# A new interleaving of the first third of a hybrid decoder layer on eight cores

### What is the reference?

```python
# D_MODEL 2048, SEQ 256, one layer; 64 SSM groups of 64 states; 16 heads, 4 key/value heads of 64
def reference(x, ...):
    h = rms_norm(x, attn_norm[l])
    proj = h @ w_in[l]
    u, q, kc, vc, ks_, vs_, kw, vw, gates = jnp.split(proj, IN_SPLITS, axis=-1)
    y_ssm = s5_glu(u, ...)            # diagonal complex states over time, then gelu, then a GLU
    y_nsa = nsa_mixer(q, kc, vc, ks_, vs_, kw, vw, gates, ...)
    x = x + jnp.concatenate([y_ssm, y_nsa], axis=-1) @ w_out[l]
    h = rms_norm(x, ffn_norm[l])
    x = x + swiglu(h, w_ffn_gate[l], w_ffn_up[l], w_ffn_down[l])
    return rms_norm(x, final_norm)

def s5_glu(u, ...):
    bu_re = jnp.einsum('blgh,gph->blgp', ug, bb_re)      # bb = f * b, f from the state's decay and step
    bu_im = jnp.einsum('blgh,gph->blgp', ug, bb_im)
    _, _, x_re, x_im = lax.associative_scan(..., (a_b_re, a_b_im, bu_re, bu_im), axis=1)
    y = einsum(x_re, c_re) - einsum(x_im, c_im) + d * ug
    y = jax.nn.gelu(y.reshape(B_, L_, D_SSM))
    ab = y @ w_glu.astype(jnp.float32) + b_glu.astype(jnp.float32)
    a, b = jnp.split(ab, 2, axis=-1)
    return (a * jax.nn.sigmoid(b)).astype(u.dtype)
```

### What does the change do?

The slots of the stream, the order of pieces on all engines, some homes in SBUF and a few operations change; the matrix work stays the same. The slots cmp and q alternate, key and v alternate, and slots key 2, v 2 move behind the glu slots. On TensorE one `states` and one or two `queries` stand between any two dense halves; `gate` stands behind the first half of cmp 1; `readout` moves from behind v 2 to behind key 1, and the linear units stand around the second half of key 2. The last doubling of the rotation table moves from VectorE to GpSimd, input weights 1 from GpSimd to VectorE, and one `low` half from GpSimd to VectorE. `spread` on VectorE reads the last two u tiles from PSUM and scales them on the way, and ScalarE spreads the first six; before, both engines copied from `u_t` after tile 7. `carried` joins two reductions into one, and its products where there is a single row of chunks. Buffers 11 and 10 are taken behind u 7 instead of u 5 and cmp 1.

```diff
-STREAM += [("cmp", 0), ("cmp", 1), ("q", 0), ("q", 1), ("cmp", 2), ("q", 2), ("q", 3), ("cmp", 3), ("q", 4), ("q", 5)]
-STREAM += [("q", 6), ("q", 7), ("key", 0), ("key", 1), ("v", 0), ("v", 1), ("key", 2), ("v", 2)]
-STREAM += [("glu", n) for n in range(UT)] + [("key", 3), ("v", 3), ("w1", 0), ("w1", 1)] + [("out", n) for n in range(KT)]
+STREAM += [("cmp", 0), ("q", 0), ("cmp", 1), ("q", 1), ("q", 2), ("cmp", 2), ("q", 3), ("q", 4), ("q", 5), ("q", 6)]
+STREAM += [("cmp", 3), ("q", 7), ("key", 0), ("v", 0), ("key", 1), ("v", 1)]
+STREAM += [("glu", n) for n in range(UT)] + [("key", 2), ("v", 2), ("key", 3), ("v", 3), ("w1", 0), ("w1", 1)] + [("out", n) for n in range(KT)]
...
-POOL_LOWS = (27,)
+POOL_LOWS = ()
...
-FREED = {("u", 3): [(8, None), (9, None)], ("u", 5): [(11, "x")], ("cmp", 1): [(10, "u")],
+FREED = {("u", 3): [(8, None), (9, None)], ("u", 7): [(11, "factors"), (10, "u")],
...
             inner_powers()                       # GpSimd
-            input_weights(1)
-            input_weights(2)
...
             nc.gpsimd.memset(up[:, :, NCH:], 0.0).then_inc(zero_done, 1)
-            pool.wait_ge(cols_done, 1)
+            input_weights(2)
+            pool.wait_ge(first_wt_done, 2)
...
-            for m in (1, 2, 4, 8):
+            for m in (1, 2, 4, 8, 16):
                 rotations(m)
...
-            def spread(q, s, a, b):              # ScalarE
-                copy(up[32 * s:32 * s + 32, 4 * a + q:4 * b:4, 0:NCH], u_t[32 * q:32 * q + 32, a:b, s:OLD:STEP])
+            def spread(s, a, b):
+                for q in range(4):
+                    copy(up[32 * s:32 * s + 32, 4 * a + q:4 * b:4, 0:NCH], u_t[32 * q:32 * q + 32, a:b, s:OLD:STEP])
...
-            for q in range(4):                   # VectorE, behind lo(18)
-                spread(q, 0, 3, UT)
-            lo(19)
...
+            for s in range(STEP):                # VectorE, behind keep(7)
+                for q in range(4):
+                    part_ = slice(32 * q, 32 * q + 32)
+                    last = tt(up[32 * s:32 * s + 32, 24 + q::4, 0:NCH], ps[part_, 2:4, s:OLD:STEP],
+                              rstd[part_, s:OLD:STEP].unsqueeze(1).broadcast_to([32, 2, NCH]), ALU.mult)
+                if s in (0, 2):
+                    lo(17 + s // 2)
...
-                chunk_sum(m)
-                if m == 1:
-                    lo(22)
-                    last_rotations()
-                    lo(23)
...
             quarter("cmp", 0, 0)                 # TensorE
-            quarter("cmp", 1, 0)
+            quarter("cmp", 1, 0, (0,))
+            gate()
+            states(0)
             queries(0)
+            quarter("cmp", 1, 0, (1,))
+            states(1)
             queries(1)
             quarter("cmp", 2, 0, (0,))
-            gate()
-            states(0)
-            states(1)
+            states(2)
+            queries(2)
             quarter("cmp", 2, 0, (1,))
-            queries(2)
+            states(3)
             queries(3)
-            states(2)
-            states(3)
-            quarter("cmp", 3, 0)
-            for n in range(4, 8):
-                queries(n)
+            queries(4)
+            quarter("cmp", 3, 0, (0,))
             states(4)
+            queries(5)
+            queries(6)
+            quarter("cmp", 3, 0, (1,))
+            queries(7)
             states(5)
             turn_queries()
-            quarter("key", 0, 2)
+            quarter("key", 0, 2, (0,))
             states(6)
+            quarter("key", 0, 2, (1,))
             states(7)
+            v_tile(0)
             quarter("key", 1, 2)
-            v_tile(0)
             v_tile(1)
-            quarter("key", 2, 2)
+            readout()
+            quarter("key", 2, 2, (0,))
+            for k in range(4):
+                linear_unit(k)
+            quarter("key", 2, 2, (1,))
+            for k in range(4, UT):
+                linear_unit(k)
             v_tile(2)
-            readout()
-            for k in range(UT):
-                linear_unit(k)
             quarter("key", 3, 2)
             v_tile(3)
             compress()
```

More of the change, by code:

```diff
@@ L83, in place @@
     return STREAM.index((kind, n))
-LAST_TAKE = {0: place("u", 0), 2: place("cmp", 1), 3: place("glu", 7), 19: place("out", 15), 20: place("key", 3)}
-FREED = {("u", 3): [(8, None), (9, None)], ("u", 5): [(11, "x")], ("cmp", 1): [(10, "u")],
-         ("q", 3): [(12, "rows")], ("key", 0): [(20, "blocks")], ("key", 1): [(0, "weights")], ("key", 2): [(19, "rotation")], ("v", 0): [(14, ("input", 0))],
-         ("v", 1): [(15, ("input", 1))], ("v", 2): [(16, ("input", 2))],
-         ("glu", 3): [(13, "y")],
+LAST_TAKE = {0: place("u", 0), 2: place("u", 2), 3: place("glu", 7), 19: place("out", 15), 20: place("key", 3)}
+FREED = {("u", 3): [(8, None), (9, None)], ("u", 7): [(11, "factors"), (10, "u")],
+         ("cmp", 2): [(12, "rows")], ("q", 7): [(20, "blocks")], ("key", 0): [(0, "weights")], ("v", 0): [(14, ("input", 0))],
+         ("v", 1): [(15, ("input", 1)), (19, "rotation"), (13, "y")], ("v", 2): [(16, ("input", 2))],
          ("v", 3): [(17, ("input", 3)), (18, ("input", 3))],
@@ L180, in build @@
         xt = at(96, "xt", [P, KT, SEQ])
-        b_sb = [at(kib, f"b_sb{n}", [P, QP, 2, NS]) for n, kib in enumerate((179, 96, 100, 179))]
+        b_sb = [at(kib, f"b_sb{n}", [P, QP, 2, NS]) for n, kib in enumerate((179, 96, 108, 179))]
         sq = at(112, "sq", [P, 2, KT // 4, SEQ])
@@ L186, in build @@
         bias_sb = at(125.25, "bias_sb", [HEADS, SPAN])
-        pick = at(126.5, "pick", [GROUPS, COLS])
         up = at(120, "up", [P, PAIRS, NCH + OWN])
-        f_sb = [at(kib, f"f_sb{n}", [P, QP, 2, NS]) for n, kib in enumerate((120, 131))]
+        f_sb = [at(kib, f"f_sb{n}", [P, QP, 2, NS]) for n, kib in enumerate((104, 131))]
         w_t = [at(kib, f"w_t{n}", [P, 2, QP, NS]) for n, kib in enumerate((141.5, 135))]
@@ L274, in build @@
         pow_in = put("pow_in", [P, 3, PAIRS, IN])
+        pick = at(small[0] / 1024, "pick", [GROUPS, COLS])
         pow_out = put("pow_out", [P, 3, PAIRS, OUT])
@@ L277, in build @@
         part = put("part", [P, 2, 2 * PAIRS * OUT])
+        gain3 = part[0:JT, 0]
         own2 = part[:].rearrange("p n (r t) -> p (n r) t", t=OWN)
@@ L402, in load @@
                         sp.wait_ge(du_done, 1)
[L403 to L406, removed]
+                    elif free == "factors":
+                        sp.wait_ge(wt_done, 1)
                     elif free == "blocks":
@@ L465, in _ @@
                     load_b(3)
-                if i == place("q", 2):
+                if i == place("q", 0):
                     sp.dma_start(gate_w[:], gatew_in[:, :, :, :]).then_inc(gw_in, 16)
-                if i == place("glu", 3):
+                if i == place("glu", 6):
                     sp.wait_ge(first_turned_done, 1)
-                    sp.wait_ge(wt_done, 3)
+                    sp.wait_ge(wt_done, 2)
                     sp.dma_start(c_sb[:].rearrange("p r i h -> p (r i h)"), c_in[:, :]).then_inc(c_sem, 16)
@@ L481, in _ @@
                     sp.dma_start(x1[:], x_own[:, :]).then_inc(xo_in, 16)
-                    slot_used(sp, given_up(19))
-                    for to, of in ((gain2, ffn_gain), (gain3, fin_gain)):
-                        sp.dma_start(to[:], of[:, :]).then_inc(gain_in, 16)
+                    sp.wait_ge(states_done, 1)
+                    for to, of in ((gain2[:], ffn_gain), (gain3, fin_gain)):
+                        sp.dma_start(to, of[:, :]).then_inc(gain_in, 16)
                 load(i)
@@ L774, in weights_block @@
             def weights_block(n):
-                if n == 0:
-                    act.wait_ge(first_wt_done, 1)
+                if n < 2:
+                    act.wait_ge(first_wt_done, n + 1)
                 else:
-                    act.wait_ge(wt_done, n)
+                    act.wait_ge(wt_done, n - 1)
                 act.wait_ge(cst_in, 16)
@@ L790, in factors @@
                 act.wait_ge(f_ps, n + 1)
[L791 to L794, removed]
+                if n >= 2:
+                    act.wait_ge(first_wt_done, n - 1)
                 bank = 4 + 2 * (n % 2)
@@ L855, in _ @@
             hi(10)
+            act.wait_ge(h_done, 4)
+            act.wait_ge(xo_done, 1)
             factors(0)
             hi(11)
+            act.wait_ge(proj_done, 3)
+            act.wait_ge(sum_ps, 1)
+            act.wait_ge(bias_ps, 1)
+            act.wait_ge(bias_out, 16)
+            spread(3, 0, 3)
             hi(12)
+            spread(2, 0, 3)
             factors(1)
             hi(13)
+            spread(1, 0, 3)
             weights_block(0)
             hi(14)
+            spread(0, 0, 3)
             hi(15)
             factors(2)
+            act.wait_ge(proj_done, 6)
+            spread(3, 3, 6)
             hi(16)
+            spread(2, 3, 6)
             hi(17)
+            spread(1, 3, 6)
+            hi(18)
+            spread(0, 3, 6)
             factors(3)
```

(141 more changed lines are left out.)

17 lines of the change are left out of this document (5 added, 12 removed).

### Where does the old version spend its time?

How to read it: one execution, slowest core, us unless ns; L and a number is a source line. 1 busy time by engine, 2 the same in 40 slices (tenths; PEclk the granted TensorE clock), 3 DMA queues, 4 the chain that set the end, 5 groups by cost and what they waited for, 6 DMA issues and landing times.

```text
span 625.1 us, 8725 instructions; the slowest of 8 cores (619.6 to 625.1 us)
## 1 busy us (share of the span) xinstructions
PE 420.0 (67%) x3824; PEld 237.1 (38%) x3824; DVE 166.0 (27%) x275; ACT 116.5 (19%) x206; POOL 109.1 (17%) x167
## 2 busy tenths in 40 slices
PE   2999998998797398764563656555556655464546
PEld 2999987797464153321121222222222101010001
DVE  3876869899760421000000000000000000000000
ACT  5836672344213232000000000000000100000000
POOL 3889988830000100000000000000000000000000
PEclk9999999799999598955568565667565756776767
DMA  7999999988699999999999999999999999999994
GB/s 215 335 327 326 323 333 312 344 268 321 212 323 336 340 343 334 335 338 344 330 347 339 335 343 341 344 332 345 338 345 340 346 338 346 344 339 342 341 343 166
DMA packets 23386, 203.03 MB, mean 325 GB/s; under 512 B 2823, under 2 KB 4328, under 8 KB 6708
## 3 DMA queue, kind: packets, MB, share of 16 engines
q1 hardware_dynamic: 21992, 201.28, 95.3%
q10 hardware_dynamic: 1356, 1.19, 0.6%
HBM read 201.61 MB, written 0.85 MB: 324 GB/s over the span
## 4 chain that ended last, share of the span: by engine, by line
PE 46%; another core or an unknown queue 20%; DMA 18%; DVE 10%; issue 3%; SPq 1%; ACT 1%; POOLq 0%; ACTq 0%; DVEq 0%; POOL 0%
PE ps L1360 45%; DMA pair<-doubles 7%; DMA ring<-stream 6%; DMA bt<-bias_copies 3%; DVE low L1007 3%; DVE part L1007 2%; DMA xt<-xt 2%; DVE up L1248 2%; PE ps L1363 1%; DVE bu L1007 1%; DVE agg L1133 1%; DVE bu L1292 1%; SPq L427 1%; DVE rot L1007 0%
## 5 line engine op out<-in xcount | busy, mean ns | idle before, releaser
L1360 PE MATMUL ps<-pair,h_t 128*32 128x256 f32 x1024 | 108.1, 587 | 90.7 <-DMA pair<-doubles 90.7
L1360 PE MATMUL ps<-pair,ff_t 128*32 128x512 f32 (+1 forms) x360 | 71.1, 936 | 59.0 <-DMA pair<-doubles 59.0
L1360 PEld LDWEIGHTS ps<-pair,h_t 128*32 128x32 f32 x1024 | 42.4, 155 | 151.6 <-DMA pair<-doubles 82.6
L1360 PE MATMUL ps<-h_parts,w_hi 128*128 128x256 f32 x512 | 71.9, 294 | 11.5 <-ACT w_hi L713 11.0
L1360 PEld LDWEIGHTS ps<-h_parts,w_hi 128*128 128x128 f32 x512 | 67.3, 199 | 15.1 <-ACT w_hi L713 11.4
L1007 DVE TENSOR_TENSOR ff<-ps,sg 128x128 f32<-128x128 f32 x11 | 3.2, 291 | 243.6 <-ACT sg L995 243.6
L1360 PEld LDWEIGHTS ps<-pair,ff_t 128*32 128x32 f32 x360 | 13.8, 146 | 115.9 <-issue 70.6
L1007 DVE TENSOR_TENSOR low<-ring,w_hi 128x1024 fp32r<-128x1024 f32 x39 | 53.1, 1367 | 14.1 <-ACT w_hi L713 13.4
L713 ACT ACTIVATE w_hi<-ring 128x1024 fp32r<-128x1024 f32 x40 | 41.4, 1051 | 35.6 <-PE ps L1360 32.5
L995 ACT ACTIVATE sg<-ps 128x128 f32<-128x128 f32 x11 | 3.0, 277 | 239.9 <-PE ps L1360 239.9
L1360 PE MATMUL ps<-h_parts,low 128*128 128x256 f32 x256 | 37.2, 289 | 3.8 <-DVE low L1007 3.8
(11 more groups left out here) (219 smaller groups left out, 396.9 us busy)
## 6 DMA issues: line engine op xcount, KB each, us to landing
pair<-doubles SPq DMA_DIRECT2D x53, 2048.0 KB, 51.8
ring<-stream SPq DMA_DIRECT2D x76, 1024.0 KB, 17.6
xt<-xt SPq DMA_DIRECT2D x4, 512.0 KB, 10.5
ring<-ends SPq DMA_DIRECT2D x4, 512.0 KB, 12.0
b_sb<-b SPq DMA_DIRECT2D x4, 512.0 KB, 8.7
pair<-doubles SPq DMA_DIRECT2D x1, 1024.0 KB, 47.2
pair<-ends SPq DMA_DIRECT2D x2, 512.0 KB, 47.4
bias_copies<-bias_sb ACTq DMA_DIRECT2D x1, 576.0 KB, 16.6
```

The lines of the kernel that those rows point to most:

```text
L1360: return nc.tensor.matmul(o, a, b, start=start, stop=stop)
```

### How fast was the old version?

| what | value |
|---|---|
| time before, median of 2 runs | 630.97 us (626.5 and 635.43) |
| the profiled execution, own time | 626.9 us |
| its span on the slowest core | 625.1 us (cores 619.6 to 625.1) |
| mean granted TensorE clock, by core | 0.735 to 0.768 |
| PE, PEld, DVE, ACT, POOL busy | 67%, 38%, 27%, 19%, 17% |
| weights read, rate over the span | 201.61 MB, 324 GB/s |
| DMA share by slice, 40 slices | 7999999988699999999999999999999999999994 |
| chain that ended last | PE 46%, another core or unknown queue 20%, DMA 18%, DVE 10% |

### Faster or slower?

New time over old: 0.9969, so close to no change.

The changed kernel takes 624.94 us (median of 33 runs, 623.15 to 628.23) where the kernel before takes 626.98 us (median of 32). The ratio is 0.9969, with a 95% interval from 0.9960 to 0.9978: about 1.9 us are gained, a third of the 6 us that were forecast, and clear of the noise. The profiled execution of the changed kernel has cores of 617.4 to 623.3 us.

The account below looks back on a forecast made before the run. The prediction took the weight stream as the bound, losing 10.4 us where it stands from 125 to 175 us. With 6 us of that recovered from an undisturbed time of about 626.5 us, it forecast 621 us, range 614 to 630.

Parts of the forecast that it names:

- VectorE's shorter way to the states: VectorE ahead of the states: cheaper spreading, doubling moved away, two lows fewer, input weights 1 added; states ready 8 to 10 us earlier.
- What bounds the kernel: Whole kernel: the weight stream bounds it, so saved engine work counts only where the stream stands, from 125 to 175 us.
- the doubling, put at some 6 us: VectorE ahead of the states: the last doubling of the rotation leaves this engine, saving some 6 us.
- The 16 products from PSUM: Spreading on VectorE: products of two tiles each take some 6 us instead of copies of 5.65 and 4.16 us; 4 us go.
- The size of what can be won: Stream from 125 to 175 us: rates of 295, 251 and 252 against 339 GB/s mean 10.4 us lost.
- I take 6 of the 10.4 us as recovered: Stream from 125 to 175 us: earlier states win back 6 us of the loss; TensorE can give back only some 5 at once.
- The way to the other side, buffers 10 and 11 behind the spreading: In-order queue stands behind the spreading, GpSimd delays folds: two 7 us stalls, nothing won, 640 us; slower by over 2%: 0.05.

### Why the prediction had the side and missed the size

The main cause of the outcome: VectorE's shorter way to the states made the gain, and it stayed small because the queue that issues the weight stream is in order, and its head waited 8.9 us for something else, the last half of v 1 (the second slot of value weights). The stand to be won was also smaller, in the mean of the cores, than the prediction took it. Gain and wait were each tried alone. The kernel before with only the last doubling moved to GpSimd and the reductions joined came to a ratio of 0.9959 [0.9942, 0.9976], as much as the whole change (0.9969 [0.9960, 0.9978]). The changed kernel with the buffer behind that wait given up early, and all engines' work and order kept, came to 0.9935 [0.9913, 0.9957].

The time follows the bytes that the stream has moved by the end of the dense stage, because behind it the stream runs at the same rate in both kernels. Over the first 200 us the change gained 4.5 GB/s (309.5 to 314.0 GB/s in the mean of the cores), which is 0.9 MB or 2.6 us at 340.5 GB/s; 1.9 us were measured. The other runs keep this rule within about 1 us, from -4.9 to +6.7 us.

- **What bounds the kernel: held.** The prediction said that the weight stream does, and that only its stand from 125 to 175 us can be won. From 200 to 600 us the DMA engines are always busy in both kernels.
- **VectorE's shorter way to the states: held.** Forecast was 8 to 10 us; on core 4 the last sum ended at 152.7 instead of 161.9 us, 9.2 us sooner. One term was left out and one was small: the joined reductions were not in the sum, and the doubling, put at some 6 us, had taken 7.1 us. The 16 products from PSUM were put at some 6 us; they took 1.41 + 2.86 + 1.41 = 5.7 us on core 0.
- **The size of what can be won: too large.** The stand was put at 10.4 us, from the rates of the slowest core of the profiled execution against 339 GB/s. By the same measure the mean of the eight cores lost 8.4 us (282 GB/s from 125 to 175 us). As idle DMA time the slowest core lost 9.4 us, another one only 3.7 us, and the mean was 6.8 us.
- **"I take 6 of the 10.4 us as recovered": this is the step that failed.** It took earlier states for earlier buffers. But the issuing queue is in order, and its head from about 142 to 152 us was a slot (39, counted from 0) that waited for the last half of v 1, not for the states. TensorE used that half at 151.7 us, where it had done so at 150.6 us, because the low half that it needs now stands behind the scans and four products in VectorE's program (149.24 us), where it had stood between the two scans (148.09 us), and TensorE waited 2.91 us for it. Only the two slots behind it came sooner, from 157.4 and 162.0 us to about 153 and 155 us. Mean idle DMA time from 125 to 175 us fell from 6.8 to 4.5 us, by 2.3 us, and by rate the loss fell from 8.4 to 5.3 us: 3.1 us and not 6. With the buffer of that slot given up behind key 1, and engines and order kept, the ratio fell from 0.9969 to 0.9935; with the next one freed early too it was 0.9922 [0.9897, 0.9947], not clear of 0.9935. Even then only some 4.9 us were gained, so the two waits at the head (for v 1, then for the states) account for about 3 of the 4 us that were missing, and the stand that was put too large accounts for the rest, as far as such intervals tell. With the low half moved ahead of the products it was 0.9939, an interval that still touches that of the changed kernel.
- **What the rest of the change brings, the new order above all: nothing that was measured.** The old order with the last doubling moved to GpSimd and the joined reductions took 624.37 us, ratio 0.9959 [0.9942, 0.9976], no worse than the whole change. The new order with the doubling and the split reductions back on VectorE took 631.0 us beside 623.65 us, ratio 1.0107 [1.0084, 1.0130]. There one block of VectorE work held one low half, TensorE waited 4.41 us and the stream stood for 8 us between 90 and 125 us. How much of this belongs to the order and how much to the place of the block stays open.
- **The way to the other side, buffers 10 and 11 behind the spreading: did not happen.** The prediction feared that the in-order queue would stand there. Idle DMA time from 90 to 125 us was 0.4 us in both kernels, in the mean of the cores. The mean rate there did fall, from 326 to 322 GB/s, which is 0.5 us; from 125 to 175 us it rose from 282 to 303 GB/s, which is 3.1 us. Why the rate fell although the DMA engines were busy stays open.

For the choice of what to look at, the Trainium skill, "Perfetto Trace Analysis", section "Identifying the Most-Contended Engine", advises HBM utilization instead of occupancy for DMA. The same page of the Trainium skill, section "Engine Utilization", gives 358 GB/s as a core's share; by that figure the 324 GB/s over the span of the kernel before are an estimated 91% of it. The trace agrees that the stream is the most contended part: the DMA engines are busy throughout from 200 to 600 us. It also agrees on the choice: the 309.5 and 314.0 GB/s of the first 200 us, in the mean of the cores, told the gain (2.6 us, 1.9 measured) better than the idle DMA time of core 4 from 125 to 175 us, which fell from 9.4 to 4.3 us.

### What carries over to other kernels?

In a kernel bound by one stream that is issued in order, list for each slot which wait is at the head and when it ends, before pricing a shorter chain; work that ends sooner pays only if the head waits for it. Take the size of a stand from the mean of all cores and not from the slowest one. An operation that frees the head should stand ahead of a long chain in its engine's program: here one low half of 1.2 us stood behind 4.7 us of products, TensorE waited 2.9 us for it, and every slot behind the head waited too. Moving it ahead of the products gave 0.9939 where the changed kernel had 0.9969, at the edge of the noise.

### What did the runs show of the hardware?

A short wait of TensorE can be followed by a lower granted clock, and need not be. In the changed kernel's core 4, TensorE waited 2.91 and 1.08 us between 147 and 153 us, and behind the readout 16 matmuls took 3.78 us that took 2.17 us elsewhere on that core; the granted clock was 0.68 from 150 to 155 us and 0.64 from 155 to 160 us, that is partly at 1.2 instead of 2.4 GHz. In the run with the doubling back on VectorE, a wait of 4.41 us was followed by a granted clock of 0.53 from 105 to 110 us, and 16 state matmuls took 3.55 us instead of 1.92 us. In the kernel before, core 4, a wait of 1.53 us that ended at 116.75 us was followed by a clock of 0.50 up to 123 us; but waits of 0.96 and 1.69 us between 165 and 171 us were not, the clock stayed at 1.00 there. No run set out to separate what decides this. In the changed kernel the slow matmuls fell into the stand of the stream and behind it the stream ran at full share, so no loss of time from it was seen.

DMA loads that one engine issues in order wait together: on all eight cores of the changed kernel the load at the head waited 8.5 to 9.6 us for its buffer, and giving that one buffer up early, with the work and the order of all engines kept, took the ratio from 0.9969 to 0.9935.
